# One-hot rows on VectorE eight tokens at a time, their gate products on GpSimd, over 41 steps

## What was changed

The one-hot rows are made for eight tokens at a time instead of four, all on VectorE; before, GpSimd made all of the second kind (hot2) for the first half of the tokens and half of them for the second half, one token at a time. The product of the first kind (hot1) with the gates goes from VectorE to GpSimd, in one instruction for eight tokens. TensorE's products and ScalarE's evictions keep their number and shape. The stage ends with step 40 instead of 34, the routing takes one unit in each step, and the gate groups of part 0 move to products 12, 13, 14 and 15 of u2. The buffers are 2 of 4 KB for each kind in the first half and 3 in the second (before: 4 and 8 of 2 KB).

```diff
-ROUTE_AT = {1: 1, 4: 1, 5: 2, **{s: 1 + (s % 3 == 2) for s in range(6, 21)}}
-MARKS_AT = {0: ((0, 0), (0, 1)), 21: ((1, 0),), 22: ((1, 1),)}
-SUMS_AT, TURN_AT = {2: (0, 0), 3: (0, 1), 23: (1, 0), 24: (1, 1)}, {4: 0, 25: 1}
-for _i in range(16):
-    QUADS_AT[7 + _i] = range(2 * _i, 2 * _i + 2)
-for _i in range(8):
-    QUADS_AT[27 + _i] = range(QUADS // 2 + 4 * _i, QUADS // 2 + 4 * _i + 4)
+ROUTE_AT = {1, *range(4, 27)}
+BEST_AT, MARKS_AT = 27, {0: ((0, 0), (0, 1)), 27: ((1, 0),), 28: ((1, 1),)}
+SUMS_AT, TURN_AT = {2: (0, 0), 3: (0, 1), 29: (1, 0), 30: (1, 1)}, {4: 0, 31: 1}
+EIGHTS = S // 8
+EIGHTS_AT = {s: (i,) for i, s in enumerate(s for s in range(7, 28) if (s - 7) % 4 < 3)}
+EIGHTS_AT.update({33 + i: (EIGHTS // 2 + 2 * i, EIGHTS // 2 + 2 * i + 1) for i in range(8)})
...
-GATE_AT = {0: (7, 9, 11, 13), **{p: (0, 4, 8, 12) for p in range(1, PARTS)}}
+GATE_AT = {0: (12, 13, 14, 15), **{p: (0, 4, 8, 12) for p in range(1, PARTS)}}
...
-        hot1 = [[at(f"hot1_{b}{i}", PH0 + 2 * i * KB, [P, 4, N_KEYS]) for i in range(n)] for b, n in enumerate((4, 8))]
+        hot1 = [[at(f"hot1_{b}{i}", PH0 + 4 * i * KB, [P, 8, N_KEYS]) for i in range(n)] for b, n in enumerate((2, 3))]
...
 (VectorE)
-                    for q in QUADS_AT.get(step + 1, ()):
-                        e.wait_ge(turn_in, q // (QUADS // 2) + 1)
-                        if hot_freed(q) > 0:
-                            e.wait_ge(hot_mm, hot_freed(q))
-                        hot_rows(hots(q)[0], 0, q).then_inc(hot1_in, 1)
-                        if hot2_ready(q)[0] is hot2_dve:
-                            hot_rows(hots(q)[1], 1, q).then_inc(hot2_dve, 1)
-                    for q in QUADS_AT.get(step + 1, ()):
-                        e.wait_ge(hot1_in, q + 1)
-                        e.tensor_tensor(hots(q)[0][:], hots(q)[0][:],
-                                        by_choice[:, 2, 4 * q:4 * q + 4].unsqueeze(2).broadcast_to([P, 4, N_KEYS]), ALU.mult
-                                        ).then_inc(hot1_gated, 1)
+                    for i in EIGHTS_AT.get(step + 1, ()):
+                        b = i // (EIGHTS // 2)
+                        e.wait_ge(turn_in, b + 1)
+                        if hot_freed(i) > 0:
+                            e.wait_ge(hot_mm, hot_freed(i))
+                        hot_rows(hots(i)[0][:], 0, 8 * i, 8).then_inc(hot1_in, 1)
+                        hot_rows(hots(i)[1][:], 1, 8 * i, 8).then_inc(hot2_in, 1)
 (GpSimd)
-                for q in range(b * QUADS // 2, (b + 1) * QUADS // 2):
-                    if hot2_ready(q)[0] is hot2_pool:
-                        if hot_freed(q) > 0:
-                            e.wait_ge(hot_mm, hot_freed(q))
-                        for k in range(4):
-                            hot = e.tensor_scalar(hots(q)[1][:, k, :], row("iota"), by_choice[:, 1, 4 * q + k:4 * q + k + 1], None,
-                                                  ALU.is_equal)
-                        hot.then_inc(hot2_pool, 1)
+                for i in range(b * EIGHTS // 2, (b + 1) * EIGHTS // 2):
+                    e.wait_ge(hot1_in, i + 1)
+                    e.tensor_tensor(hots(i)[0][:], hots(i)[0][:],
+                                    by_choice[:, 2, 8 * i:8 * i + 8].unsqueeze(2).broadcast_to([P, 8, N_KEYS]), ALU.mult
+                                    ).then_inc(hot1_pool, 1)
```

More of the change, by code:

```diff
@@ L191, in pair_tiles @@
     return m // 2 % 2, (n, n + 1)
-ROUTE_AT = {1: 1, 4: 1, 5: 2, **{s: 1 + (s % 3 == 2) for s in range(6, 21)}}
-MARKS_AT = {0: ((0, 0), (0, 1)), 21: ((1, 0),), 22: ((1, 1),)}
-SUMS_AT, TURN_AT = {2: (0, 0), 3: (0, 1), 23: (1, 0), 24: (1, 1)}, {4: 0, 25: 1}
-QUADS, QUADS_AT = S // 4, {}
-for _i in range(16):
-    QUADS_AT[7 + _i] = range(2 * _i, 2 * _i + 2)
-for _i in range(8):
-    QUADS_AT[27 + _i] = range(QUADS // 2 + 4 * _i, QUADS // 2 + 4 * _i + 4)
+ROUTE_AT = {1, *range(4, 27)}
[4 more added lines that the diff above has]
+EIGHTS_AT.update({33 + i: (EIGHTS // 2 + 2 * i, EIGHTS // 2 + 2 * i + 1) for i in range(8)})
 STORE_AT = {}
-for _s, _qs in QUADS_AT.items():
-    for _q in _qs:
-        if _q % 4 == 3:
+for _s, _es in EIGHTS_AT.items():
+    for _e in _es:
+        if _e % 2:
             STORE_AT[_s + 1] = STORE_AT.get(_s + 1, 0) + 1
-GATE_AT = {0: (7, 9, 11, 13), **{p: (0, 4, 8, 12) for p in range(1, PARTS)}}
+GATE_AT = {0: (12, 13, 14, 15), **{p: (0, 4, 8, 12) for p in range(1, PARTS)}}
 class Side:
@@ L290, in build @@
         marked, pick_mul = sem("marked"), sem("pick_mul")
-        hot1_in, hot1_gated, hot2_pool, hot2_dve, hot_mm, stage_in = (sem(n) for n in (
-            "hot1_in", "hot1_gated", "hot2_pool", "hot2_dve", "hot_mm", "stage_in"))
+        hot1_in, hot1_pool, hot2_in, hot_mm, stage_in = (sem(n) for n in (
+            "hot1_in", "hot1_pool", "hot2_in", "hot_mm", "stage_in"))
         u_sum, u_act, gate_mul, hid_hi_in, hid_lo_in, gf_mul, y_sq = sem("u_sum"), sem("u_act"), sem("gate_mul"), sem("hid_hi_in"), sem("hid_lo_in"), sem("gf_mul"), sem("y_sq")
@@ L394, in build, with hots, hot_freed @@
         picked = at("picked", PH0 + 16 * KB, [P, NB, 3, NE])
-        by_choice = at("by_choice", PH0 + 29 * KB, [P, 3, S])
-        hot1 = [[at(f"hot1_{b}{i}", PH0 + 2 * i * KB, [P, 4, N_KEYS]) for i in range(n)] for b, n in enumerate((4, 8))]
[L398 to L417, removed]
+        by_choice = at("by_choice", PH0 + 28 * KB, [P, 3, S])
+        hot1 = [[at(f"hot1_{b}{i}", PH0 + 4 * i * KB, [P, 8, N_KEYS]) for i in range(n)] for b, n in enumerate((2, 3))]
+        hot2 = [[at(f"hot2_{b}{i}", SCR + (16 + 4 * i) * KB if i < 2 else PH0 + 12 * KB, [P, 8, N_KEYS]) for i in range(n)]
+                for b, n in enumerate((2, 3))]
+        def hots(i):
+            b = i // (EIGHTS // 2)
+            return hot1[b][i % (2 + b)], hot2[b][i % (2 + b)]
+        def hot_freed(i):
+            b = i // (EIGHTS // 2)
+            return 2 * max(i - 1 - b, b * (EIGHTS // 2))
         stage = [at(f"g_stage{i}", SCR + 8 * KB * i, [P, PARTS, PT, PT]) for i in range(2)]
@@ L780, in build_g @@
                         turn(4, [picked[:, b, k, :] for k in range(3)]).then_inc(turn_mm, 1)
[L781 to L785, removed]
-                        for k in range(4):
-                            last = e.matmul(psum[side_bank(q)][:, k * P:(k + 1) * P], second[:, k, :], first[:, k, :],
-                                            start=True, stop=True)
-                        last.then_inc(hot_mm, 1)
+                    for i in EIGHTS_AT.get(step, ()):
+                        first, second = hots(i)
+                        e.wait_ge(hot2_in, i + 1)
+                        e.wait_ge(hot1_pool, i + 1)
+                        for half in range(2):
+                            q = 2 * i + half
+                            open_bank(side_bank(q), (stage_in, q + 1))
+                            for k in range(4):
+                                last = e.matmul(psum[side_bank(q)][:, k * P:(k + 1) * P], second[:, 4 * half + k, :],
+                                                first[:, 4 * half + k, :], start=True, stop=True)
+                            last.then_inc(hot_mm, 1)
                     yield
@@ L1278, in build_g @@
                 for step in range(3 * PT):
-                    if step in (0, 21):
-                        exp_of_choices(step // 21)
+                    if step in (0, BEST_AT):
+                        exp_of_choices(step // BEST_AT)
                     if step in TURN_AT:
@@ L1285, in build_g @@
                                      ACT.Copy).then_inc(turn_in, 1)
[L1286 to L1293, removed]
+                    for i in EIGHTS_AT.get(step, ()):
+                        for q in (2 * i, 2 * i + 1):
+                            s, at_t = q // 4 % 2, q % 4 * 4
+                            e.wait_ge(hot_mm, q + 1)
+                            if q >= 8 and at_t == 0:
+                                e.wait_ge(g_out[s], 16 * (q // 8))
+                            e.activation(stage[s][:, :, at_t:at_t + 4, :].rearrange("p a t j -> p t a j"),
+                                         psum[side_bank(q)][:].rearrange("p (t a j) -> p t a j", t=4, a=PARTS),
+                                         ACT.Copy).then_inc(stage_in, 1)
                     yield
@@ L1317, in u_products @@
                         e.wait_ge(turn_in, 2)
-                    if p == 2 and n == 5:
-                        e.wait_ge(hot_mm, QUADS)
+                    if p == 2 and n == 12:
+                        e.wait_ge(hot_mm, 2 * EIGHTS)
                     half_of(acts[p % 3][:, n, :], f"u{p}", n).then_inc(half_in, 1)
@@ L2014, in mark_places @@
                 if (b, i) == (1, 1):
-                    e.wait_ge(hot_mm, QUADS // 2)
+                    e.wait_ge(hot_mm, EIGHTS)
                 e.wait_ge(dve_step, own.n)
@@ L2035, in sum_of_choices, with hot_rows @@
```

(10 more changed lines are left out.)

## What the kernel has to compute

```python
v1, i1 = lax.top_k(s1, PEER_TOPK)
v2, i2 = lax.top_k(s2, PEER_TOPK)
cand = (v1[..., :, None] + v2[..., None, :]).reshape(T, PEER_HEADS, ...)
cidx = (i1[..., :, None] * N_KEYS + i2[..., None, :]).reshape(T, PEER_HEADS, ...)
sc, sel = lax.top_k(cand, PEER_TOPK)
eidx = jnp.take_along_axis(cidx, sel, axis=-1)
gates = jax.nn.softmax(sc, axis=-1)
...
    act = jax.nn.gelu(jnp.einsum('cd,ced->ce', xc, u_emb[ic]))
    return jnp.einsum('ce,ced->cd', gc * act, v_emb[ic])
```

## Where the time went without the edit

| | before |
|---|---|
| median of 3 runs | 3378.96 us (3372.67 to 3381.36) |
| profiled execution's own time | 3373.43 us |
| its span | 3371.6 us |
| PE busy | 3289.1 us (98%) |
| DVE busy | 2086.8 us (62%) |
| ACT busy | 1517.8 us (45%) |
| POOL busy | 276.8 us (8%) |

### Profiler output for the unedited kernel

The page is one execution under the profiler, slowest core; times in us unless marked ns, Lnnn a source line. Parts: engine busy times, 40 slices in busy tenths (PEclk is TensorE's granted clock), DMA queues, the critical chain, the costliest instruction groups (busy, mean ns, idle before and its releaser), DMA issues.

```text
span 3371.6 us, 41748 instructions
## 1 busy us (share of the span) xinstructions
PE 3289.1 (98%) x17540; PEld 2813.7 (83%) x17540; DVE 2086.8 (62%) x2317; ACT 1517.8 (45%) x1745; POOL 276.8 (8%) x244
## 2 busy tenths in 40 slices
PE   8989999899999999999999999999999999999999
PEld 7878988787888888888888887788897888888887
DVE  7865799975555546464666656456666555545554
ACT  6754434444343434343444455445444444434442
POOL 1000039770000000000000001000000000000000
PEclk9999999999999999999999999999999999999999
DMA  5434445575555554646556554433545455555554
GB/s 211 162 116 172 163 150 187 176 224 221 205 212 190 202 208 181 218 181 225 188 217 228 185 197 170 157 133 135 199 166 204 178 186 185 195 191 183 187 189 173
DMA packets 101930, 628.00 MB, mean 186 GB/s; under 512 B 9712, under 2 KB 26736, under 8 KB 29296
## 3 DMA queue, kind: packets, MB, share of 16 engines
q1 hardware_dynamic: 101744, 625.34, 51.8%
HBM read 606.43 MB, written 18.87 MB: 185 GB/s over the span
## 4 chain that ended last, share of the span: by engine, by line
PE 88%; DVE 5%; POOL 3%; ACT 2%; issue 1%; DMA 1%; SPq 0%; DVEq 0%; ACTq 0%
PE bank L570 27%; PE bank L511 14%; PE bank L512 14%; PE bank L513 14%; PE bank L571 14%; POOL hot L2435 2%; DVE w_lo L1602 2%; PE bank L578 1%; ACT w_hi L1009 1%; PE bank L787 1%; PE bank L681 1%; PE bank L632 0%; DMA w_raw<-in_u_cols 0%; POOL small L2400 0%; PE bank L904 0%
## 5 line engine op out<-in xcount | busy, mean ns | idle before, releaser
L1602 DVE TENSOR_TENSOR w_lo<-w_raw,w_hi 128x2048 fp32r<-128x2048 f32 (+1 forms) x552 | 1273.7, 2308 | 929.5 <-ACT w_hi L1009 929.2
L570 PE MATMUL bank<-h,w_hi 128*128 128x512 f32 x4224 | 1503.1, 400 | 12.6 <-DVE w_lo L1602 10.2
L1009 ACT ACTIVATE w_hi<-w_raw 128x2048 fp32r<-128x2048 f32 (+1 forms) x552 | 1053.9, 1909 | 667.9 <-PE bank L513 490.5
L571 PE MATMUL bank<-h,w_lo 128*128 128x256 f32 x4224 | 1187.4, 281 | 0.0
L570 PEld LDWEIGHTS bank<-h,w_hi 128*128 128x128 f32 x4224 | 797.2, 189 | 208.1 <-issue 10.5
L571 PEld LDWEIGHTS bank<-h,w_lo 128*128 128x128 f32 x4224 | 801.2, 190 | 0.5
L513 PE MATMUL bank<-w_hi,hid_lo 128*128 128x512 f32 x1376 | 535.3, 389 | 0.0
L511 PE MATMUL bank<-w_hi,hid_e 128*128 128x512 f32 x896 | 348.9, 389 | 0.0
L512 PE MATMUL bank<-w_lo,hid_e 128*128 128x512 f32 x896 | 348.6, 389 | 0.0
L513 PEld LDWEIGHTS bank<-w_hi,hid_lo 128*128 128x128 f32 x1376 | 258.3, 188 | 53.4
L2435 POOL TENSOR_SCALAR hot<-rows,by_choice 128x128 f32<-128x128 f32 x192 | 206.4, 1094 | 30.4 <-ACT by_choice L1284 19.4
(11 more groups left out here) (314 smaller groups left out, 3244.4 us busy)
## 6 DMA issues: line engine op xcount, KB each, us to landing
w_raw<-in_u_cols SPq DMA_DIRECT2D x128, 1024.0 KB, 4.8
w_raw<-in_v_rows SPq DMA_DIRECT2D x128, 1024.0 KB, 4.8
w_raw<-in_w_gu SPq DMA_DIRECT2D x88, 1024.0 KB, 4.8
w_raw<-in_w_down SPq DMA_DIRECT2D x44, 1024.0 KB, 4.7
w_raw<-in_w_gate SPq DMA_DIRECT2D x40, 1024.0 KB, 4.8
w_raw<-in_w_dil SPq DMA_DIRECT2D x24, 1024.0 KB, 4.8
w_raw<-in_w_out SPq DMA_DIRECT2D x16, 1024.0 KB, 4.8
w_raw<-in_w_pq SPq DMA_DIRECT2D x16, 1024.0 KB, 4.8
```

Source lines behind the costliest of these rows:

```text
L570: e.matmul(psum[g.bank[n]][:], hi[:, cut:cut + P], both, start=t == 0, stop=False)
L571: last = e.matmul(psum[g.bank[n]][:, 0:S], lo[:, cut:cut + P], a[:, t, 0, :], start=False, stop=t == g.tiles - 1)
L1009: e.activation(w_hi[i % N_SPLIT][:, 0:n], w_raw[i % N_RAW][:, 0:n], ACT.Copy).then_inc(w_hi_in, 1)
L1602: e.tensor_tensor(w_lo[s][:, 0:n], w_raw[i % N_RAW][:, 0:n], w_hi[s][:, 0:n].bitcast(F32), ALU.subtract).then_inc(w_lo_in, 1)
```

## Forecast, written ahead of the run

The prediction took TensorE, working 98% of the span, to bound the kernel, with gains only from its idle stretches. Its terms, -4 - 4 - 2 - 2 + 5 = -7 us, gave 3372 us, range 3357 to 3385.

## On the chip

New time over old: 1.0052, so slower.

The changed kernel takes 3396.9 us (median of 5 runs, 3392.6 to 3399.5) against 3381.1 us of the kernel before in the same comparison: ratio 1.0052, 95% interval 1.004 to 1.0064. It is slower by 0.5%. The profiled execution took 3392.61 us, its span is 3390.8 us; the profiled execution before had a span of 3371.6 us.

What follows compares the result with a forecast made beforehand.

Steps and rivals of the forecast that it cites:

- VectorE was to get 25 us less work: One-hot passes on VectorE: 144 of 512 elements, about 106 us, become 64 of 1024, about 80 us; estimated 25 us less.
- less of the stretch to 2510 ns that the weight split shows beside GpSimd: VectorE's weight split in the gates' stage: its lengthening beside GpSimd was expected to shrink; no separate size given.
- the 3.1 us predicted: Each new GpSimd product was taken as half of the 6248 ns product; two per step make 6.2 us.
- no longer sets the second half: GpSimd in the second half: two products, 6.2 us, fit into a step that TensorE fills for over 9 us.
- The 4 us hoped for from 650 to 740 us: Gain on TensorE from 650 to 740 us, where the chain ran on GpSimd's one-hot rows: 4 us.
- The end gets worse: End of the gates' stage: later loads and four gate groups in consecutive products, partly hidden, cost 5 us.
- the way to a slower kernel: Loads' wait and four gate groups add up unhidden: some 15 us against 7 gained, 3387 us; slower had chance 0.17.
- the sum of -7 us: Whole kernel: -4 - 4 - 2 - 2 + 5 = -7 us, giving 3372 us.
- 4 us from 500 to 640 us: Gain on TensorE from 500 to 640 us, where routing is also spread out: 4 us.
- 2 us of clock: Gain on TensorE from its clock: some 2 us.
- 2 us of other stalls: Stalls elsewhere that the lighter VectorE shortens: 2 us gained.

## Looking back

### Why the prediction was wrong

**The main cause.** The change lost because GpSimd's new product and VectorE's instructions with two inputs take turns, so that the product stops VectorE. Each of the 32 products of 128 x 1024 elements adds 1.69 us to the VectorE instruction that comes after its start (the weight split, the subtraction that makes w_lo, takes 3.98 us instead of 2.29), 54 us in all. With the hold VectorE paces TensorE: a step of the second half of the tokens (the work beside one chunk of weights) takes VectorE 10.48 us without a pause, and TensorE is busy for 9.46 of them. So the hold becomes time: with the products left out the kernel took 3359.2 us, ratio 0.9949 to the kernel before; with equal products added back into a tile that nobody reads it took 3384.8 us, ratio 1.0025; the changed kernel has 1.0052. So of a loss of about 1.0% against the kernel without products, 0.76% is the hold. The remaining 0.27% goes with the hand-over from VectorE by GpSimd to TensorE: the kernel in which nobody waits for the products lacks it, and TensorE's idle time just ahead of the one-hot products is 17.3 us there against 29.0 in the changed kernel.

**The step that failed: VectorE was to get 25 us less work, "and less of the stretch to 2510 ns that the weight split shows beside GpSimd".** VectorE got 27.6 us busier. The passes that make the one-hot rows were sized right (64 at 1215 ns, 74 us, in the kernel without products). The stretch was read wrongly: the sum had no term for what the new products do to VectorE, and expected less stretch as GpSimd's 206 us of one-hot rows went away. But a mean mixes: in the kernel before the split took 2.37 us beside the rows, and 6.71 us once, beside one of the four two-input products that the kernel already had. Three splits beside such products (4.64, 4.19 and 6.71 us) made 8.7 of the 10 us by which all 46 splits exceed 2.29 us, so taking GpSimd's rows away could gain less than 2 us on the splits. The timelines of the kernel before, VectorE and GpSimd from 633 us and then from 567 us, showed it:

```profile
633.87 6.71 DVE L1602 TENSOR_TENSOR w_lo<-w_raw,w_hi 128x2048 fp32r<-128x2048 f32 x1
```

```profile
633.80 4.63 POOL L2424 TENSOR_TENSOR eq<-eq,val 128x2048 f32<-128x2048 f32 x1 [7.41 <-DVE eq L2017]
```

```profile
567.77 2.37 DVE L1602 TENSOR_TENSOR w_lo<-w_raw,w_hi 128x2048 fp32r<-128x2048 f32 x1
```

```profile
568.21 22.06 POOL L2435 TENSOR_SCALAR hot<-rows,by_choice 128x128 f32<-128x128 f32 x22
```

In the first pair the product ends at 638.43 us and the split at 640.58, again 2.15 us later: VectorE stood still for nearly the whole product. The change replaced instructions that hardly disturb VectorE by 32 of the kind that does, and GpSimd's fall from 277 to 162 us busy hid that. That the product's 2.81 us came near the 3.1 us predicted is in part luck: the mean of 6248 ns that was halved holds waits for VectorE, and a product of that size without such a wait took 4.63 us.

The Trainium skill says it: by "SBUF — State Buffer", section Who interferes with whom, a VectorE instruction with two inputs in SBUF contends with a GpSimd instruction that reads SBUF. The Trainium skill calls the sharing there an exclusive lock, and says that the order of issue decides who blocks. The traces agree for products with two inputs: VectorE's next split ended 2.15 us after the product, whether the product took 2.81 or 4.63 us. With one input on GpSimd the hold was shorter than the instruction: 0.84 us, where GpSimd worked on for 2.63 us.

**GpSimd "no longer sets the second half".** Right for GpSimd itself, with 5.6 us of products in a step. But the step went from 9.02 to 10.48 us, because VectorE, with 3.98 us of split, 0.41 of a sum and 6.32 of passes, had no idle time in it. The 4 us hoped for from 650 to 740 us were not to be had in these steps either: without any product the step took 9.1 to 9.2 us, as long as before, and TensorE was busy in all of it.

**"The end gets worse", charged at 5 us.** The loss at the end was there and was sized too high: the idle time of TensorE in the 160 us around the end of the stage went from 5.4 to 8.1 us, 2.7 us. As the way to a slower kernel it was the wrong one to name: with the old shares of the engines in the new layout the kernel took 3378.2 us, ratio 1.0002, so the layout with its four gate groups in a row costs nothing in sum that can be measured.

**What the change is worth without the hold.** Without the products the kernel is 19 us faster than before; that is no version of it, since it leaves out the gates. With the gate products put back on VectorE and nothing on GpSimd it took 3377.0 us against 3377.8 us: 39 us of products on VectorE leave no gain that can be measured. The smaller gains in the sum of -7 us (4 us from 500 to 640 us, 2 us of clock, 2 us of other stalls) were not measured one by one. Of the shares of work that hold the gates, three stand within 1.2 us of each other: that of the kernel before, the same shares in the new layout, and everything on VectorE. Only the one that was chosen is slower.

### What to carry to other kernels

Work handed from VectorE to GpSimd is not free when VectorE is the busy one: where both engines run instructions with two inputs they take turns, so add GpSimd's working time to VectorE's. Here the product cost VectorE 1.69 us on GpSimd and 1.22 us done by itself. And before a mean is used, look at the longest and the shortest instruction of the group, and at what ran beside each.

### What the runs showed of the hardware

Products with two inputs on GpSimd and VectorE's instructions with two inputs took turns. All 32 products of the changed kernel started while a VectorE pass was running, and ended 1.75 to 1.76 us after that pass; the VectorE instruction that came next ended after the product by its own length less 0.14 us (2.15 us for a split, 1.08 us for a pass). VectorE's instructions with one input were not held: a reduction inside a product took 2.27 us, as elsewhere.

GpSimd waits as well. In the changed kernel a product of 128 x 2048 elements took 4.63 us when VectorE had no two-input instruction running at its start, and 6.60 us when a split still had 2.12 us to go:

```profile
673.77 4.63 POOL L2412 TENSOR_TENSOR eq<-eq,val 128x2048 f32<-128x2048 f32 x1 [5.56 <-DVE eq L2010]
683.16 6.60 POOL L2412 TENSOR_TENSOR eq<-eq,val 128x2048 f32<-128x2048 f32 x1 [4.76 <-DVE eq L2010]
683.01 2.28 DVE L1595 TENSOR_TENSOR w_lo<-w_raw,w_hi 128x2048 fp32r<-128x2048 f32 x1
```

So of the new product's 2.81 us, 1.05 us is the rest of the pass that was running, and the 1.76 us after it are about what VectorE lost. It is the same with one input: the product with a constant took 3.69 us with 1.05 us of a pass left at its start and 3.14 us with 0.51 left, 2.63 us after the pass both times.

With one input of 1024 elements on GpSimd the hold was 0.84 us, with two inputs 1.69 us. The Trainium skill, "GPSIMD Engine Reference", section Instruction dispatch, states that GpSimd's two inputs share one read port in turn. The doubled hold agrees with it. What else sets the hold is open: a product of 2048 elements with two inputs held a split for 4.42 us, more than twice as long. The short one-input rows of 128 elements before (1094 ns each) stretched a split that ran beside about two of them by 0.08 us (2.37 against 2.29).

A one-input product with a constant took GpSimd longer than the two-input product of the same 1024 elements, 3.54 against 2.81 us; why was not tried.
